# Banded attention: two query tiles rotated during the recurrence's last products, and VectorE's other work put behind the copies of turned weights

### What does this kernel compute?

```python
def partial_rotary(t, positions):
    ...
    t1, t2 = tf[..., :half], tf[..., half:ROT_DIM]
    out = jnp.concatenate([t1 * cos - t2 * sin, t2 * cos + t1 * sin, tf[..., ROT_DIM:]], axis=-1)

def window_gqa_sink(q, k, v, sink):      # 512 tokens, 8 query heads, 2 key heads, blocks of 128
    ...
    s = jnp.einsum('bnqhgd,bnkhd->bnhgqk', qb, kb).astype(jnp.float32) * (ATT_HEAD_DIM ** -0.5)
    ...
    s = jnp.where(valid[None, :, None, None], s, -jnp.inf)      # |query - key| <= 128
    m = jnp.maximum(jnp.max(s, axis=-1, keepdims=True), sk)
    p = jnp.exp(s - m)
    p = p / (jnp.sum(p, axis=-1, keepdims=True) + jnp.exp(sk - m))
    o = jnp.einsum('bnhgqk,bnkhd->bnqhgd', p.astype(v.dtype), vb)
```

### What was edited?

Query tiles 0 and 1 are rotated in the second round of the recurrence, after its last level and ahead of VectorE's reciprocals. There too the cosines and sines are multiplied with the scale and the norm factor of the keys (`k_c`, `k_s`), so that the rotation of the keys reads the projection from PSUM without a scaling step before it. Query tile 2 is rotated before the keys, tile 3 in rounds 1 and 2. The low parts of the recurrence's result are computed before the first maxima. In each round all that VectorE does beside denominators and copy now stands between the copy of the turned weights and the maxima of head v+2. GpSimd begins the squares of the memory input after the fifth division of an output. Buffers move (`rot_t`), and two are added.

```diff
@@ -188,7 +188,8 @@
         w_pT = [place(f"w_pT{e}", XH_AT + (6 + 3 * e) * TILE, [P, 3, S]) for e in range(2)]
         w_o = [place(f"w_o{e}", TMP + (1 + e) * TILE, [P, BLK, P]) for e in range(2)]
 
-        rot_t = place("rot_t", hid(23), [P, S])
+        rot_t = place("rot_t", hid(25), [P, S])
+        k_c, k_s = place("k_c", hid(35), [P, S]), place("k_s", hid(21), [P, S])
         v_f, va = place("v_f", hid(19), [P, S]), place("va", hid(14), [P, BLK, P])
         band = place("band", hid(12), [P, 384])
         wa_const_r = place("wa_const_r", hid(15), [P, 6 * P], F32R)
@@ -371,7 +372,7 @@
         WINDOW_AT = {1: (0, 0), 2: (1, 0), 0: (2, 0), 3: (2, 2 * P)}
         WINDOW_OF = TURNED_OF
         WINDOW_ORDER = [[1], [2], [0, 3]]
-        ROTATED = ["q0", "k", "q1", "q2", "q3"]
+        ROTATED = ["q0", "q1", "q2", "k", "q3"]
         LEVELS = 10
 
         BRANCHES = [(0, 0), (1, 0), (0, 1), (1, 1), (2, 0), (2, 1), (3, 0), (3, 1)]
@@ -1134,6 +1135,15 @@
                             gate_out(level // 2 - 1)
                     if level and level % 2 == 0:
                         split_lo((c + 2 + level // 2, 0))
+                if it == 1:
+
+                    dve.wait_ge(ls_scores, it * 2 * LEVELS + 2 * 9 + 2)
+                    dve.wait_ge(rope1_ready, 3)
+                    dve.wait_ge(acc_evac, T0["gla"] + 12)
+                    dve.scalar_tensor_tensor(k_c[:, :], rope_c[:, :], WIN_D ** -0.5, rstd[:, :], ALU.mult, ALU.mult).then_inc(rope1_ready, 1)
+                    dve.scalar_tensor_tensor(k_s[:, :], rope_s[:, :], WIN_D ** -0.5, rstd[:, :], ALU.mult, ALU.mult).then_inc(rope1_ready, 1)
+                    rotate(0, qa[:, 0, :])
+                    rotate(1, qa[:, 1, :])
                 for e in range(2):
 
                     o = TA[e][:, :, :].rearrange("p a n -> p (a n)")
@@ -1155,17 +1165,12 @@
                     for e in range(2):
                         recurrent_lo(it, e)
 
-            ls_heads(0)
-            ls_heads(1)
-
-
-            def partners(i, target):
-
-                dve.wait_ge(rope1_ready, 3)
+            def partners(i, target, sines=rope_s):
+
                 if i:
                     dve.wait_ge(rot_step, 3 * i)
                 for low, high in ((0, WIN_D), (WIN_D, 0)):
-                    ins = dve.tensor_tensor(rot_t[low:low + WIN_D, :], target[high:high + WIN_D, :], rope_s[high:high + WIN_D, :], ALU.mult)
+                    ins = dve.tensor_tensor(rot_t[low:low + WIN_D, :], target[high:high + WIN_D, :], sines[high:high + WIN_D, :], ALU.mult)
                 ins.then_inc(rot_step, 1)
 
             def turned_by(i, target):
@@ -1179,6 +1184,9 @@
 
                 partners(i, target)
                 turned_by(i, target)
+
+            ls_heads(0)
+            ls_heads(1)
 
             def maxima(v):
 
@@ -1227,37 +1235,43 @@
                 dve.tensor_tensor(att_lo[:, j, :], ps[:, 7, :], att_hi[:, j, :].bitcast(F32), ALU.subtract).then_inc(att_ready, 1)
 
             t0 = T0["kv_a"]
-            rotate(0, qa[:, 0, :])
+            dve.wait_ge(acc_evac, t0)
+            rotate(2, qa[:, 2, :])
+
+            key = ps[:, t0 % 4, :]
             dve.wait_ge(kv_done, 1)
-            dve.scalar_tensor_tensor(k_f[:, :], ps[:, t0 % 4, :], WIN_D ** -0.5, rstd[:, :], ALU.mult, ALU.mult).then_inc(acc_evac, 1)
+            dve.wait_ge(rope1_ready, 5)
+            partners(3, key, k_s)
+            dve.tensor_tensor(k_f[:, :], key, k_c[:, :], ALU.mult).then_inc(acc_evac, 1)
             dve.wait_ge(acc_evac, t0 + 1)
-            rotate(1, k_f[:, :])
-            dve.wait_ge(rot_step, 6)
+            dve.wait_ge(rot_step, 10)
+            dve.tensor_tensor(k_f[:, :], k_f[:, :], rot_t[:, :], ALU.add).then_inc(rot_step, 2)
+            dve.wait_ge(rot_step, 12)
             dve.tensor_scalar(k_z[0][:, :], k_f[:, :], pc("kv_half", 0), None, ALU.mult).then_inc(k_padded, 1)
+            for e in range(2):
+                recurrent_lo(1, e)
             maxima(0)
-            rotate(2, qa[:, 1, :])
             maxima(1)
             dve.wait_ge(chunk_done, C0["kv_a"] + 1)
             dve.tensor_tensor(v_f[:, :], ps[:, 7, :], rstd[:, :], ALU.mult).then_inc(acc_evac, 1)
             for v in range(WIN_HEADS):
                 denominators(v)
                 turned(v)
-                if v:
-                    out_divided(v - 1)
+                if v == 1:
+                    partners(4, qa[:, 3, :])
+                if v == 2:
+                    turned_by(4, qa[:, 3, :])
                 if v == 4:
                     split_lo((C0["kv_a"] + 1, 0))
                 if v == 6:
                     split_lo((C0["kv_a"] + 2, 0))
+                if v:
+                    out_divided(v - 1)
+                if v >= 4 and v % 2 == 0:
+                    out_lo(v // 2 - 2)
                 if v + 2 < WIN_HEADS:
                     maxima(v + 2)
-                if v in (0, 2):
-                    partners(3 + v // 2, qa[:, 2 + v // 2, :])
-                if v in (1, 3):
-                    turned_by(3 + v // 2, qa[:, 2 + v // 2, :])
-                if v in (1, 2):
-                    recurrent_lo(1, v - 1)
-                if v >= 3 and v % 2:
-                    out_lo(v // 2 - 1)
+            out_lo(2)
             out_divided(WIN_HEADS - 1)
             out_lo(3)
 
@@ -1671,6 +1685,7 @@
 
             acc, square = ssum[:, 0:MEM], sq[:, 0:MEM]
             pool.wait_ge(mem_landed, 16)
+            pool.wait_ge(wa_ot, 5)
             pool.tensor_tensor(acc, mem_raw[:, 0, :], mem_raw[:, 0, :], ALU.mult).then_inc(mem_sq_ready, 1)
             for k in range(1, KT):
                 pool.wait_ge(mem_sq_ready, 2 * k - 1)
```

### What did one profiled run look like?

How to read it: one execution, slowest core, us unless ns; L and a number is a source line. 1 busy time by engine, 2 the same in 40 slices (tenths; PEclk the granted TensorE clock), 3 DMA queues, 4 the chain that set the end, 5 groups by cost and what they waited for, 6 DMA issues and landing times.

```text
span 2797.0 us, 33641 instructions
## 1 busy us (share of the span) xinstructions
PE 2765.2 (99%) x12824; PEld 2292.3 (82%) x12824; DVE 1427.1 (51%) x1391; ACT 1002.9 (36%) x1093; POOL 513.1 (18%) x366
## 2 busy tenths in 40 slices
PE   8999999999999999999999999999999999999999
PEld 6978789888888888888778888888888888888887
DVE  5778766556654354443475544434343455644422
ACT  3433534434342243432263434324343222243421
POOL 1134104040011220052123100121010321500100
PEclk9999999999999999999999999999999999999999
DMA  4221033322223222222202222322222322222232
GB/s 164 76 76 67 27 114 127 106 76 90 100 95 105 102 94 98 97 105 100 104 31 76 90 99 96 105 105 91 105 90 99 111 91 105 91 97 98 90 105 90
DMA packets 38812, 264.97 MB, mean 95 GB/s; under 512 B 4432, under 2 KB 4944, under 8 KB 7376
## 3 DMA queue, kind: packets, MB, share of 16 engines
q1 hardware_dynamic: 37152, 259.01, 26.4%
q10 hardware_dynamic: 1584, 4.87, 0.5%
HBM read 261.77 MB, written 2.10 MB: 94 GB/s over the span
## 4 chain that ended last, share of the span: by engine, by line
PE 96%; DVE 3%; ACT 1%; issue 0%; DMA 0%; POOL 0%; DVEq 0%; SPq 0%; POOLq 0%; ACTq 0%
PE ps L1760 30%; PE ps L1762 30%; PE ps L1761 30%; PE ps L1916 1%; PE ps L1982 1%; PE ps L2307 1%; PE ps L2279 1%; PE ps L1938 1%; DVE w_lo L891 0%; PE ps L2013 0%; PE ps L2291 0%; ACT w_hi L444 0%; DMA stage<-in_stream 0%; PE ps L1800 0%; DVE small L1192 0%
## 5 line engine op out<-in xcount | busy, mean ns | idle before, releaser
L1760 PE MATMUL ps<-x_hi,w_hi 128*128 128x512 f32 x2400 | 943.9, 393 | 12.6 <-DVE w_lo L966 12.6
L444 ACT ACTIVATE w_hi<-stage 128x2048 fp32r<-128x2048 f32 x241 | 462.2, 1918 | 1357.1 <-PE ps L1762 1355.7
L1762 PE MATMUL ps<-x_hi,w_lo 128*128 128x512 f32 x2400 | 934.4, 389 | 0.0
L1761 PE MATMUL ps<-x_lo,w_hi 128*128 128x512 f32 x2400 | 934.4, 389 | 0.0
L891 DVE TENSOR_TENSOR w_lo<-stage,w_hi 128x2048 fp32r<-128x2048 f32 x241 | 601.8, 2497 | 400.3 <-ACT w_hi L444 400.3
L1760 PEld LDWEIGHTS ps<-x_hi,w_hi 128*128 128x128 f32 x2400 | 451.1, 188 | 108.0 <-DVE x_lo L973 12.5
L1761 PEld LDWEIGHTS ps<-x_lo,w_hi 128*128 128x128 f32 x2400 | 451.2, 188 | 95.4 <-issue 3.4
L1762 PEld LDWEIGHTS ps<-x_hi,w_lo 128*128 128x128 f32 x2400 | 450.8, 188 | 94.2
L1760 PE MATMUL ps<-f_hi,w_hi 128*128 128x512 f32 x880 | 342.7, 389 | 0.0
L1761 PE MATMUL ps<-f_lo,w_hi 128*128 128x512 f32 x880 | 342.3, 389 | 0.0
L1762 PE MATMUL ps<-f_hi,w_lo 128*128 128x512 f32 x880 | 342.3, 389 | 0.0
(11 more groups left out here) (395 smaller groups left out, 2612.2 us busy)
## 6 DMA issues: line engine op xcount, KB each, us to landing
stage<-in_stream SPq DMA_DIRECT2D x242, 1024.0 KB, 4.8
h<-in_x SPq DMA_DIRECT2D x4, 512.0 KB, 7.4
h<-in_x ACTq DMA_DIRECT2D x2, 1024.0 KB, 5.6
out_x<-h SPq DMA_DIRECT2D x8, 256.0 KB, 5.8
stage<-in_stream SPq DMA_DIRECT2D x4, 256.0 KB, 8.5
mem_raw<-in_mem ACTq DMA_DIRECT2D x1, 1024.0 KB, 4.8
mask_f<-in_constants ACTq DMA_DIRECT2D x1, 448.0 KB, 3.4
pos_i<-in_positions ACTq DMA_DIRECT2D x1, 256.0 KB, 2.6
```

The lines of the kernel that those rows point to most:

```text
L444: act.activation(w_hi[slot][:, :], stage[slot][:, :], ACT.Copy).then_inc(hi_ready, 1)
L1760: pe.matmul(out_ap, wh, xh, start=first, stop=False)
L1761: pe.matmul(out_ap, wh, xl, start=False, stop=False)
L1762: return pe.matmul(out_ap, wl, xh, start=False, stop=last)
```

### How long did it take before?

| | |
|---|---|
| median of 3 runs | 2799.4 us (2798.93 to 2800.52) |
| the profiled execution: its time, its span | 2798.82 us, 2797.0 us |
| TensorE (PE) busy | 2765.2 us, 99% of the span |
| VectorE (DVE) busy | 1427.1 us, 51% |
| ScalarE (ACT) busy | 1002.9 us, 36% |
| GpSimd (POOL) busy | 513.1 us, 18% |
| granted TensorE clock | 0.999 of full speed |
| chain that ended last | PE 96%, DVE 3%, ACT 1% |

### Faster or slower?

Run time stayed within half a per cent, down by 0.34%.

| | before | after |
|---|---|---|
| median | 2800.28 us (7 runs, 2798.93 to 2801.64) | 2790.67 us (7 runs, 2790.28 to 2791.63) |
| ratio | | 0.9966, 95% interval 0.9955 to 0.9978 |
| the traced execution: its time, its span | 2798.82 us, 2797.0 us | 2791.28 us, 2789.5 us |
| mean granted clock of every execution | 0.999 | 1.000 |

The forecast was 5.0 us.

What follows compares the result with a forecast made beforehand. TensorE, busy 99% of the span, was taken to bound the kernel, so only its attention waits could go: 4.4 + 1.2 + 0.4 - 0.5 = 5.5 us at best, taken as 5.0 us, giving 2794.4 us (2791.8 to 2797.6 us).

Steps and rivals of the forecast that it cites:

- Four of the five waits for the copy go: Attention: TensorE's next scores wait for VectorE's copy of the turned weights, 4.4 us in five waits; round 0's keeps about 0.5 us.
- the waits for `v_f` and the keys go: Attention's opening: TensorE's 1.2 us wait for the values and 0.4 us at the first scores behind the keys disappear.
- The moved work goes into the gap behind the copy: VectorE, attention rounds: 1.39 us rotation and 0.69 us low parts fill 0.85 us idle time; copy moves ahead about 2.1 us.
- The strongest way to a slower kernel: Attention: late maxima delay ScalarE's exponentials, the turning waits about 1 us in eight rounds, giving 2802.4 us; slower had chance 0.05.
- The products and rotations added ahead of VectorE's reciprocals cost nothing: Recurrence: about 7 us of added work falls into 10.7 us in which VectorE idles until the norms arrive.
- 4.4 + 1.2 + 0.4 - 0.5 = 5.5 us at best: Attention: waits for the copy, `v_f` and the keys, less what round 0 keeps, summed as TensorE's greatest gain.
- GpSimd's delayed squares are needed only in the merge: Behind the attention: the merge alone needs the squares, so delaying them takes nothing from TensorE.
- I take 5.0 us, as small new waits are usual: Whole kernel: the gain of 5.5 us at best was lowered to 5.0 us for small new waits.

### Why was the prediction wrong?

The forecast was 2794.4 us, within 2791.8 to 2797.6 us; measured were 2790.67 us, below the range. The largest chance, 0.59, stood on a change within 0.2%, and it was 0.34%. **The main cause of the gain is what was forecast: TensorE's waits in the attention, 6.0 us in the trace of before, 0.6 us in that of after.** What failed is the price of the waits: the sum took each at its listed length, and with what hangs on them (a low clock of TensorE behind the longest, and some 0.2 us beside each) the ones that went cost 8.4 us in one trace of the kernel before and 9.4 us in a second.

- *Four of the five waits for the copy go, that of round 0 keeps about 0.5 us; the waits for `v_f` and the keys go.* Right: 0.6 us are left, all of it in round 0. With the new order in the rounds alone, put into the kernel before, the four waits vanished and the kernel took 2792.74 us, 7.7 us less.
- *The moved work goes into the gap behind the copy.* It came out, but the gap was misread: the 0.85 us of idle time stand behind the copy and a division of 0.41 us, and the moved work of the round shown is 2.08 us. In round 1 of the changed kernel the rotation takes 1.39 us there, the next maxima follow at 323.74 us without idle time, and TensorE waits for nothing.
- *The strongest way to a slower kernel: late maxima, late exponentials, and about 1 us of waiting in each of eight rounds.* It did not come: none of these waits is in the list of after.
- *The products and rotations added ahead of VectorE's reciprocals cost nothing.* Right: 2.93 us of idle time are left in front of the reciprocals, of 10.72 us.
- *4.4 + 1.2 + 0.4 - 0.5 = 5.5 us at best, and 5.0 us to be taken.* Wrong, and this is the step that failed. The stretch from the start of the last product ahead of the first scores to the start of the first product of the merge was 54.97 us before (306.34 to 361.31) and 46.61 us after (307.18 to 353.79), 8.36 us less. What lies behind it took 2435.7 us in both. Its parts:
  - the listed waits: 6.01 - 0.61 = 5.40 us;
  - the low clock: 1.66 us. Behind the longest wait TensorE ran 3.7 us at a granted clock of 0.54. That the waits bring this about is shown in both directions. With a single wait of 1.84 us put back, the changed kernel took 2794.62 us, 4.0 us more, and its mean clock was lowered in 18 of 19 executions; in the one without the fall the wait was the same, and the kernel took 2792.28 us. With the longest wait for the copy cut from 1.46 to 0.51 us by moving GpSimd's squares alone, in the kernel before, the clock stayed up in 10 of 11 executions, and the kernel took 2796.90 us.
  - the remaining 1.30 us: about 0.2 us beside each of the six waits that went. A product that has waited doesn't overlap with the one before it, as the profile models the ends: without a wait the scores start 2.18 us after the products with the values, whose length is 2.34 us, and with one they start after the 2.34 us and the wait. The first step behind a wait is longer too (0.46 us from the waiting product to the next in place of 0.41). With the one wait of 1.84 us put back, the trace without a fall of the clock has a stretch 2.07 us longer than the changed kernel's, 0.23 us more than the wait. With the new order in the rounds alone two waits more than in the changed kernel, 1.47 us longer in all, made it 1.91 us longer, 0.22 us beside each.
- *GpSimd's delayed squares are needed only in the merge* is right, but they were taken as neutral, and beside VectorE they were not. In the traced execution of before they drew out VectorE's work ahead of the 1.46 us wait by 0.95 us. In a second trace, of 2799.78 us, they also drew out that of the next round, which made the wait there 1.85 us in place of 0.89 us. With it the stretch is 55.99 us long (306.36 to 362.35), 9.38 us more than after (6.45 us of listed waits, 1.63 us of low clock, 1.30 us beside the waits), close to the timed 9.6 us. The first trace was one of the shorter executions, and a sum from it was 1 us low even with all its rows read rightly.
- *I take 5.0 us, as small new waits are usual.* There were none: no wait that the kernel before lacked is in the list of after.

The stretch at low clock could have been read in advance: the maxima that follow the scores started 0.82 us apart in most rounds, and at 326.50 and 328.10 us, 1.6 us apart, in the one behind the longest wait, with no wait listed.

What stays open is what decides whether a wait brings the low clock. One execution in nineteen kept its clock through the wait of 1.84 us. In the second trace of the kernel before a wait of 1.56 us was followed by full clock, and the next, of 1.85 us, by the fall. One execution in eleven lost the clock in the kernel with GpSimd's squares moved, whose traced execution, at full clock, has no wait over 1.22 us in the attention.

### What carries over to other kernels?

Where TensorE is 99% busy, price a wait by more than its listed length (here 0.2 us more for each, and 1.6 to 2.9 us where the clock fell behind it): compare the durations of the products behind it with those of a round without a wait, and ask for the granted clock of that stretch, since a mean of 0.999 over the kernel hides 3.7 us at half speed. On the engine that frees the buffer TensorE waits for, put first what frees it, and everything else into the gap in which that engine waits for TensorE. Two parts of such a change can each gain most of the whole, because either takes away the one wait that brings the clock down; their gains must not be added.

### What did the runs show of the hardware?

- A wait of 1.5 to 1.9 us of an otherwise busy TensorE can bring the lower clock: 3.7 us at 0.54 in one trace, 3.5 us at 0.51 in another, 6.0 us at 0.50 in a third. The loss was 1.7, 1.6 and 2.9 us. A wait of 1.56 us in the second of these traces was not followed by it. Three waits of 0.38, 1.23 and 0.47 us within 11 us, in the kernel with the new order in the rounds alone, brought it in none of 8 executions. The two levels, 1.2 and 2.4 GHz, are those of the Trainium skill, "TensorE: Matmul & The Clock Gate", section "What's actually happening"; the traces agree, with 0.50 and 1.00.
- At full clock a wait of TensorE cost 0.23 us beside its listed 1.84 us, and 0.22 us beside each of two others, as the product behind a wait does not overlap with the one ahead of it.
- GpSimd's squares and VectorE's operations with two inputs from SBUF drew each other out: a product of 2 x 64x512 took 1.82 us in place of 1.39, a difference of 128x512 1.21 us in place of 0.68. In the changed kernel a square of 0.61 us lasted 2.54 us beside a VectorE operation of 2.58 us, and there it cost nothing, since nothing waited for it.
